# Hybrid encoder block on eight cores: output projection as a software pipeline, transposes evacuated by ScalarE

## What was changed

The work of the output projection is put in another order in the queues of ScalarE and VectorE, and the up projection's first column tile is woven into its end. `scaled` and `summed` become functions of one group each. In iteration i, ScalarE issues: y square, Ln, Exp of block i - 1; scalings 0 and 1 of block i; all four copies of the transposes of block i - 2; x square, Ln, Exp of block i - 1; scalings 2 and 3. VectorE issues: y normalization of block i - 1; sum 0 of block i; residual of i - 1; sum 1; x normalization of i - 1; sums 2 and 3. VectorE has no copies of transposes any more. TensorE does `turn(i - 2)` behind the second group of block i, not the third. The barrier between the stages is gone: the eight groups of column tile 0 are issued by the projection's TensorE code around `turn(7)` and `turn(8)`, and later steps of the up projection wait on the semaphores concerned. VectorE waits for the two gain rows first at block 0's normalization, no longer ahead of its first sum.

```diff
@@ d_pe, project(i)
-                if n == 2 and i >= 2:
+                if n == 1 and i >= 2:
                     turn(i - 2)
@@ d_pe, turn(i)
-                    pe.wait_ge(s_h2D if q % 2 == 0 else s_h2A, (e - 2) // 2 + 1)
+                    pe.wait_ge(s_h2A, e - 1)
@@ d_pe, behind project(8)
+        def up(hh, sl):
+            n = 4 * hh + sl
+            pe.wait_ge(s_y, (34, 34, 35, 35, 36, 36, 36, 36)[n])
+            if n >= 6:
+                pe.wait_ge(s_h2A, 36)
+            pe.wait_ge(s_h2A, 8 * sl + 12)
+            for k in range(16):
+                r = mm(PS(n, 0, CH), wu[0][hh][:, k, :], h2T[:, k, sl, 0:CH], start=(k == 0), stop=(k == 15))
+            r.then_inc(s_um, 1)
+
+        pe.wait_ge(s_wu[0], 32)
+        pe.wait_ge(s_h2z, 1)
+        up(0, 0)
         turn(7)
+        for hh, sl in ((0, 1), (0, 2), (1, 0), (1, 1)):
+            up(hh, sl)
         turn(8)
+        for hh, sl in ((0, 3), (1, 2), (1, 3)):
+            up(hh, sl)
@@ d_act
+        for i in range(11):
+            if 1 <= i <= 9:
+                y_stat(i - 1)
+            if i < 9:
+                scaled(i, 0)
+                scaled(i, 1)
+            if 2 <= i <= 9:
+                turned(i - 2)
+            if 1 <= i <= 9:
+                x_stat(i - 1)
+            if i < 9:
+                scaled(i, 2)
+                scaled(i, 3)
+        turned(8)
@@ d_dve
-        dve.wait_ge(s_gb2, 32)
...
+        for i in range(10):
+            if i == 1:
+                dve.wait_ge(s_gb2, 32)
+            if i >= 1:
+                y_norm(i - 1)
+            if i < 9:
+                summed(i, 0)
+            if i >= 1:
+                residual(i - 1)
+            if i < 9:
+                summed(i, 1)
+            if i >= 2:
+                turned(i - 2)
+            if i >= 1:
+                x_norm(i - 1)
+            if i < 9:
+                summed(i, 2)
+                summed(i, 3)
+        turned(8)
@@ between the stages
-    barrier()
@@ e_pool
+        pool.wait_ge(s_om2, 36)
         pool_load_wu(1)
@@ e_pe
-        for ct in range(NCT):
+        for ct in range(1, NCT):
@@ e_act
-                act.wait_ge(s_um, 8 * ct + 4 * hh + 4)
+                act.wait_ge(s_um, 8 * ct + 4 * hh + 4 if ct else 6 + 2 * hh)
@@ e_dve, ahead of the first product
+            if ct == 0:
+                dve.wait_ge(s_x1[0], 64)
+                dve.wait_ge(s_x1[1], 64)
+                dve.wait_ge(s_h2t, 36)
```

More of the change, by code:

```diff
@@ L1080, in build_program @@
         sem("x1_rsqrt"), sem("x1_normed"))
-    s_h2t, s_h2A, s_h2D, s_h2z = sem("h2_transposed"), sem("h2_evac_act"), sem("h2_evac_dve"), sem("h2_halo_masked")
+    s_h2t, s_h2A, s_h2z = sem("h2_transposed"), sem("h2_evac_act"), sem("h2_halo_masked")
+    s_um, s_t2, s_t1, s_t0, s_ge, s_G = (sem("up_matmul"), sem("tap2"), sem("tap1"), sem("tap0"), sem("gelu"), sem("gated"))
     def rows(i):
@@ L1166, in d_act, with scaled, y_stat @@
         act.wait_ge(s_rso, 1)
-        def scaled(i):
+        def scaled(i, n):
             tb, m = ORDER[i], rows(i)
[L1170 to L1179, removed]
+            g = 4 * i + n
+            act.wait_ge(s_om2, g + 1)
+            if g >= 2:
+                act.wait_ge(s_y, g - 1)
+            act.activation(tp[g % 2][0:m, :], PS(2 * (g % 3), 0, 512, 0, m), AF.Identity, scale=rso[0:m, 0, tb:tb + 1]).then_inc(s_tp, 1)
+        def y_stat(i):
+            z, c0, m = i % 2, 32 + i, rows(i)
             act.wait_ge(s_y, 4 * i + 4)
@@ L1187, in d_act, with x_stat @@
             act.activation(rsA[0:m, c0:c0 + 1], rsA[0:m, c0:c0 + 1], AF.Exp, scale=-0.5).then_inc(s_yrs, 1)
-            if i + 1 < 9:
-                scaled(i + 1)
+        def x_stat(i):
+            z, c1, m = i % 2, 41 + i, rows(i)
             act.wait_ge(s_ox1, i + 1)
@@ L1195, in d_act, with turned @@
             act.activation(rsA[0:m, c1:c1 + 1], rsA[0:m, c1:c1 + 1], AF.Exp, scale=-0.5).then_inc(s_xrs, 1)
-            for q in (1, 3):
+        def turned(i):
+            for q in range(4):
                 dst, src = h2_aps(i, q)
@@ L1203, in d_dve, with summed, y_norm, residual @@
             dve.tensor_copy(oH[:, g, :, :].rearrange("p f (s j) -> p f s j", j=2), (oT_sb, oT_ml)[g][:, :, :, 0:2]).then_inc(s_oh, 1)
-        dve.wait_ge(s_gb2, 32)
         dve.wait_ge(s_rso, 1)
-        def summed(i):
+        def summed(i, n):
             z, tb, m = i % 2, ORDER[i], rows(i)
[L1209 to L1222, removed]
+            g = 4 * i + n
+            dve.wait_ge(s_tp, g + 1)
+            if i >= 2 and n == 0:
+                dve.wait_ge(s_xsq, i - 1)
+                dve.wait_ge(s_xn, i - 1)
+                if i >= 3:
+                    dve.wait_ge(s_x1[z], 16 * ((i - 3) // 2 + 1))
+            dve.scalar_tensor_tensor(yv[z][0:m, n * 512:(n + 1) * 512], PS(2 * (g % 3) + 1, 0, 512, 0, m), rso[0:m, 1, tb:tb + 1],
+                                     tp[g % 2][0:m, :], ALU.mult, ALU.add).then_inc(s_y, 1)
+        def y_norm(i):
+            z, c0, m = i % 2, 32 + i, rows(i)
             dve.wait_ge(s_yrs, i + 1)
             dve.scalar_tensor_tensor(yv[z][0:m, :], yv[z][0:m, :], rsA[0:m, c0:c0 + 1], gpost_b[0:m, :], ALU.mult, ALU.mult).then_inc(s_u1, 1)
+        def residual(i):
+            z, m = i % 2, rows(i)
             dve.wait_ge(s_u1, i + 1)
@@ L1227, in d_dve, with x_norm @@
             dve.tensor_tensor(yv[z][0:m, :], yv[z][0:m, :], xr[z][0:m, :], ALU.add).then_inc(s_ox1, 1)
-            if i + 1 < 9:
-                summed(i + 1)
+        def x_norm(i):
+            z, c1, m = i % 2, 41 + i, rows(i)
             dve.wait_ge(s_xrs, i + 1)
@@ L1232, in d_dve, with turned @@
             dve.scalar_tensor_tensor(xnb[z][0:m, :], yv[z][0:m, :], rsA[0:m, c1:c1 + 1], gffn_b[0:m, :], ALU.mult, ALU.mult).then_inc(s_xn, 1)
[L1233 to L1236, removed]
+        def turned(i):
             if i == 0:
                 hfv = bass.AP(hf, 0, [[8, 128], [0, 16], [2, 4], [1, 2]])
-                dve.wait_ge(s_h2A, 2)
-                dve.wait_ge(s_h2D, 2)
+                dve.wait_ge(s_h2A, 4)
                 dve.tensor_tensor(h2T[:, :, :, 0:2], h2T[:, :, :, 0:2], hfv, ALU.mult).then_inc(s_h2z, 1)
[L1243 to L1247, removed]
-    barrier()
+        for i in range(10):
[17 more added lines that the diff above has]
+        turned(8)
     AR.release("wo", "oT_sb", "oT_ml", "gpost_b", "gffn_b", "xr0", "xr1", "yv0", "yv1", "xnb0", "xnb1", "tp0", "tp1", "oH")
@@ L1259, in build_program @@
     Gg = AR.alloc("Gg", [128, 4, 256], F32)
-    s_um, s_t2, s_t1, s_t0, s_ge, s_G = (sem("up_matmul"), sem("tap2"), sem("tap1"), sem("tap0"), sem("gelu"), sem("gated"))
+    pool_load_wu(0)
+    d_sp()
+    d_pe()
+    d_act()
+    d_dve()
     def e_pool():
+        pool.wait_ge(s_om2, 36)
         pool_load_wu(1)
@@ L1274, in e_pe @@
             for hh in range(2):
-                if ct >= 1:
-                    pe.wait_ge(s_t0, 2 * (ct - 1) + hh + 1)
+                pe.wait_ge(s_t0, 2 * (ct - 1) + hh + 1)
                 for s in range(4):
```

## What the kernel has to compute

```
x  = x + RMSNorm_post( concat(RMSNorm(o_A), RMSNorm(o_B)) @ w_o )   # output projection, 2048 x 2048
h  = RMSNorm_pre(x)
u  = causal depthwise conv (width 3) over positions of h @ w_up     # 2048 x 11264
x  = x + RMSNorm_post( (gelu(u_gate) * u_val) @ w_down )            # 5632 x 2048
```

## Where the time went without the edit

| | us |
|---|---|
| median of 3 runs | 2186.08 (2184.84 to 2186.13) |
| the profiled execution, its own time | 2185.58 |
| its span, slowest core (5) | 2184.5 |
| spans of the eight cores | 2172.1 to 2184.5 |
| TensorE busy in the span | 1885.8 (86%) |
| VectorE, ScalarE busy | 818.6, 760.4 (37%, 35%) |
| output projection stage | 979 to 1227 |

### Profiler output for the unedited kernel

One profiled execution on the slowest core, in us unless ns is written; L12 is line 12 of the kernel. 1 busy time (PEld: TensorE's weight loads), 2 busy tenths in 40 slices (PEclk: granted clock), 3 DMA queues, 4 the chain that ended last, 5 costly groups with the idle time before them and its releaser, 6 DMA issues.

```text
span 2184.5 us, 36891 instructions; the slowest of 8 cores (2172.1 to 2184.5 us)
## 1 busy us (share of the span) xinstructions
PE 1885.8 (86%) x13904; PEld 1334.5 (61%) x13904; DVE 818.6 (37%) x1260; ACT 760.4 (35%) x1234; POOL 96.3 (4%) x185
## 2 busy tenths in 40 slices
PE   0676899999995888988666699999999998999995
PEld 0343677777762566763222588888888887444442
DVE  1774134444443433323333344444444444010032
ACT  1462256666676244552333222222222222011020
POOL 0000000000000000000000000000000000100000
PEclk9997999999998999998888799999999999999998
DMA  6343131212101730004221344443444443944446
GB/s 127 127 139 49 24 49 21 40 21 40 21 1 27 122 66 13 8 14 124 77 78 58 78 78 78 78 72 72 72 77 78 78 78 62 179 75 76 75 125 181
DMA packets 39467, 155.99 MB, mean 71 GB/s; under 512 B 4344, under 2 KB 5752, under 8 KB 34808
## 3 DMA queue, kind: packets, MB, share of 16 engines
q0 software_dynamic: 28048, 97.00, 25.7%
q1 hardware_dynamic: 11248, 56.62, 8.1%
HBM read 233.83 MB, written 16.78 MB: 115 GB/s over the span
## 4 chain that ended last, share of the span: by engine, by line
PE 74%; DVE 7%; ACT 7%; DMA 7%; issue 5%; SPq 0%; DVEq 0%; ACTq 0%; POOL 0%
PE psA L1279 14%; PE psB L1279 14%; PE psA L1390 5%; PE psB L1390 5%; PE psB L656 4%; PE psB L661 4%; DMA out<-xo 3%; PE psA L1128 2%; PE psB L658 2%; PE psA L1130 2%; DVE xT L491 2%; DVE Am L808 2%; DMA pairsum_s<-pairsum 1%; ACT EC L772 1%; PE psA L345 1%
## 5 line engine op out<-in xcount | busy, mean ns | idle before, releaser
L1279 PE MATMUL psA<-h2T,wu 128*128 128x258 bf16 x2816 | 318.9, 274 | 1.0 <-SPq L165 1.0
L1279 PE MATMUL psB<-h2T,wu 128*128 128x258 bf16 x2816 | 316.9, 273 | 0.0
L1279 PEld LDWEIGHTS psA<-h2T,wu 128*128 128x128 bf16 x2816 | 276.4, 98 | 36.4 <-issue 1.2
L1279 PEld LDWEIGHTS psB<-h2T,wu 128*128 128x128 bf16 x2816 | 275.5, 98 | 34.2
L808 DVE TENSOR_TENSOR Am<-EZ,EC 128x516 bf16<-128x516 f32 x160 | 111.4, 696 | 233.1 <-ACT EC L772 233.1
L1008 ACT ACTIVATE Pm<-psA 128x516 bf16<-128x516 f32 x160 | 95.7, 598 | 137.6 <-PE psA L967 68.4
L1290 ACT ACTIVATE A<-psB,gp_s 128x1032 f32<-128x1032 f32 x44 | 53.4, 1213 | 256.4 <-PE psB L1279 256.4
L1290 ACT ACTIVATE A<-psA,gp_s 128x1032 f32<-128x1032 f32 x44 | 53.3, 1212 | 218.2 <-PE psA L1279 218.2
L1306 DVE SCALAR_TENSOR_TENSOR A<-psB,gp_s,A 128x1024 f32<-128x1024 f32 x44 | 56.5, 1284 | 189.7 <-ACT A L1290 189.7
L1390 PE MATMUL psA<-wdp,G 128*128 128x512 bf16 x528 | 121.6, 384 | 5.9 <-DVEq L165 5.9
L758 ACT ACTIVATE EZ<-psA 128x516 f32<-128x516 f32 x160 | 96.2, 601 | 86.6 <-DVE Am L808 66.6
(11 more groups left out here) (222 smaller groups left out, 2811.0 us busy)
## 6 DMA issues: line engine op xcount, KB each, us to landing
wu<-wup_p POOLq DMA_DIRECT2D x88, 512.0 KB, 7.0
wdp<-wdn_p POOLq DMA_DIRECT2D x44, 512.0 KB, 6.3
xa<-x_p SPq DMA_DIRECT2D x16, 1024.0 KB, 6.8
wo<-w_o POOLq DMA_DIRECT2D x4, 2048.0 KB, 16.7
xr<-x_own SPq DMA_DIRECT2D x8, 1024.0 KB, 7.4
x1s<-yv SPq DMA_DIRECT2D x8, 1024.0 KB, 4.7
xo<-x1s SPq DMA_DIRECT2D x16, 512.0 KB, 4.7
out<-xo SPq DMA_DIRECT2D x16, 512.0 KB, 5.6
```

The costliest lines, as they stand in the source:

```text
L1279: r = mm(PS(4 * hh + s, 0, CH), wu[i][hh][:, k, :], h2T[:, k, s, 0:CH], start=(k == 0), stop=(k == 15))
```

## Measured

Change in run time: -4.2%.

| | us |
|---|---|
| before, median | 2186.08 |
| changed kernel, median | 2093.3 (2092.17 to 2095.68) |
| ratio of the two | 0.9579, 95% interval 0.956 to 0.9598 |
| profiled execution: its time, its span | 2095.68, 2094.6 (core 6) |
| span of core 5 in it, before and after | 2184.5, 2090.7 |

In some executions of either kernel the cores of one die or of both ran at a lower mean clock throughout and took longer (the changed kernel once 2309.97 us, at 0.84 to 0.86 on one die), and every median here leaves those out.

A forecast was written before the change was run, and what follows sets the result against it. Queue order, not any engine's load, was taken to bound the output projection: 263.7 us to tile 1 become 170.1, 93.6 less. 2184.5 - 93.6 = 2090.9 span, plus 1.1 and 0.5, gives 2092.5 us; range 2083 to 2120.

The forecast's parts named there:

- The period: Steady output projection block: four matmul groups of 13.8 us plus 2.5 us for transposes, 16.3 us instead of 27.33.
- the turn: TensorE's transposes between a block's second and third matmul groups, including waits for ScalarE's copies: 2.5 us, before 1.7.
- No fall of the clock in the turns' holes: Mid-projection pauses of 1.0 and 0.1 us around transposes cost no clock; the other end was 21 us.
- The start and the blocks up to the projection's end: Output projection from its first matmul: 37.4 us start, 1.6 first small transposes, 89.8 for 26 groups, 15.0 for six transposes.
- 60 waits, 20 clock, 16 tail: Split of the saving in us: TensorE's waits for sums, lower clock behind them, projection's end; less 5 for longer transposes.
- tail's clock: Lower clock on the last three tile 0 groups adds 2.6 us: tile 1 at 26.3 us after P, the projection's end.
- from tile 1 on nothing is changed: Up projection from column tile 1 to the end: same time as before, its 600 us being TensorE's alone.
- third rival: Output projection: bank pairs cause the gap, blocks keep 27.3 us, only the tail gains 16 us: 2170 us; chance 0.03.
- the dip per block: Rival for the output projection: the clock still falls at each block's transposes, 21 us more, 2113 us; chance 0.09.
- the lower clock throughout: Rival: TensorE stays at the lower clock through the whole projection stage, 2188.7 us or up to 2203; chance 0.02.
- Less than the full clock for all cores at once: Rival: eight dense cores slow the 26 projection groups, 18 to 21 us more, 2111 to 2113 us; chance 0.02.
- The gap of banks: Rival: three unchanged bank pairs keep the projection's wait for a sum, 27.3 us per block, 2170 us; chance 0.03.

The follow-up runs named there:

- VectorE's old order: Changed kernel with VectorE's sums again behind the residual and the x normalization last, ScalarE and TensorE as changed: 2092.69 us, ratio 0.9581.
- transposes moved: Kernel before the change with one line changed, transposes behind a block's second matmul group instead of the third: 2162.79 us, ratio 0.9899.
- copies late: Changed kernel with ScalarE's four copies of transposes behind the x square for blocks 0 to 6, not ahead of it: 2139.88 us, ratio 0.979.
- copies shared: Changed kernel with the copies of quarters 0 and 2 on VectorE again, behind its second sum: 2123.93 us, ratio 0.9721.
- filled tail: Changed kernel with two transpose quarters per bank, plus a sixth tile 0 group and 28 unread matmuls ahead of turn(8), which uses banks 3 and 7: 2085.23 us.

## Looking back

### Right and wrong in the prediction, step by step

The period: 16.3 us predicted, 16.16 measured; the turn 2.5, measured 2.35, since the last four transposes take 0.25 and not 0.4 us. No wait for a sum: right. No fall of the clock in the turns' holes of 1.0 us: right, by the window at 1.00; its grounds were the earlier trace rows. The start and the blocks up to the projection's end: 143.8 predicted, 143.2 on core 5. The prices that the prediction named (60 waits, 20 clock, 16 tail) fit what the runs could take apart: the clock alone gives 17.2 us in six of the blocks, and the tail's 16 are 9 for the woven groups and 7 with the order.

Two steps missed, with little effect. The **tail's clock** was put in the wrong place: no fall for the hole in turn(7), a fall behind turn(8), + 2.6 us, P + 26.3. On core 5 it fell in turn(7)'s hole of 2.95 us, where the wait for turn(8) hid its 1.7 us, and tile 1 came at P + 24.3, which is the prediction's own figure for the upper level; on core 6 it also fell behind turn(8) (16 matmuls in 3.3 us), and tile 1 came at P + 25.8. The term was 0.5 to 2.0 too large. And **"from tile 1 on nothing is changed"** left out that the output's end varies by as much from core to core and from execution to execution: from the start of the last matmul it is 22.6 to 24.5 us on the cores of the kernel before and 22.9 to 27.6 here. Core 5's span of 2090.7 us is the forecast's 2090.9, but the slowest core, 6, has 2094.6, 3.7 more, although its tile 1 started at 1149.14, 0.7 ahead of the forecast's 1149.8. The two misses go against each other, and that the median lies 0.8 us from the forecast is in part luck.

One argument was wrong, though no number hung on it. The reading of the chain says that VectorE "only then sums the matmuls", and the third rival is answered with "the first sum no longer stands behind the residual". The run with VectorE's old order shows that the sums may stand behind the residual at no cost. What held the first sum was the y square's place behind the copies in ScalarE's queue. The chain showed both; VectorE's residual was its last link, not its cause. This is by elimination: no run moves the y square alone. And VectorE's queue had a like order, which neither the prediction nor a run takes apart: its own two copies stood ahead of the next y normalization. In the block of the earlier trace rows, on core 5 of the kernel before:

```profile
1076.51 0.43 DVE L1236 COPY h2T<-psB 128x512 bf16<-128x512 bf16 x1 [0.64 <-PE psB L1144]
...
1080.15 2.35 DVE L1224 SCALAR_TENSOR_TENSOR yv<-yv,rsA,gpost_b 128x2048 f32<-128x2048 f32 x1 [3.22 <-ACT rsA L1187]
```

VectorE's last copy ends at 1076.94, and then it waits 3.22 us for ScalarE. With ScalarE's order alone changed, the normalization could have come at most those 3.2 us earlier behind the transposes, an estimate, as it would still stand behind copies that wait for them. That it now begins 2.1 us ahead of the transposes needs both queues: the square ahead of ScalarE's copies, and no copies in VectorE's queue ahead of the normalization.

Of the rivals, the dip per block and the lower clock throughout did not come; the window at 1.00 excludes them. Less than the full clock for all cores at once did not come either: from the stage's start to tile 1 all eight cores took 166.5 to 167.6 us. By the rule of the Trainium skill that was cited there ("TensorE: Matmul & The Clock Gate", "Seeing it yourself", 13/16 of the clock) the 26 groups would have taken 21 us more, an estimate; this run shows none of it. The gap of banks did not stay: three pairs of banks suffice. But the other rule that was cited from the Trainium skill ("Perfetto Trace Analysis", "Optimization Strategy": consistent bubbles can mean too few buffers) does fit what was left: 1.0 us of each turn was a wait for one of two half-used banks, and placing two quarters in one took them away.

### What to carry to other kernels

When one wait repeats, follow the chain to the instruction that is late for no work of its own, and see what stands ahead of it in its queue: here the place of four small copies decided up to 47 us, while the new order of VectorE's sums decided nothing. Lay the new order out on one period with durations of the old trace; the period came out within 0.2 us here. Price the clock apart from the wait, by filling the wait with work that nothing reads: it may be a quarter of what a wait costs, and it goes by itself with the wait.

### What the runs showed of the hardware

TensorE's clock stayed at the upper level with a hole of 1.02 us in every 16 us (changed kernel). It fell with one of 2.95 us (changed kernel, turn(7)), 5.5 us (transposes moved) and 5.9 us (copies late). With one of 3.63 us (copies shared) it fell in most blocks and stayed up in one block on every core, at a hole of the same length. What a fall costs is the slow matmuls behind the hole, 0.9 to 2.3 us for the shorter ones and 2.7 for the wait of 9 us, less what the next wait hides.

Where transposes split the idle time into short pieces, the outcome differed as well. In turn(8) of the changed kernel the waits are 0.27, 0.62 and 0.84 us on core 5, and the clock stayed up; on core 6 they are 0.89, 0.62 and 0.84, and it fell. In the filled tail they are 1.44 and 1.73 us on all cores, and it fell on four cores and not on the other four. I had not expected this and can't explain it by these runs.
